# Two transformer blocks on one core: steps divided at trips between engines, retention between MoBA's halves, w_out in the order RWKV, retention, MoBA

## The chip, the core and the metric

The kernel runs on one core of a Trainium2 chip. The metric is the device time of one execution, in microseconds. A run gives one time; the profile comes from one profiled execution of the same program. TensorE is called PE in the rows, VectorE DVE, ScalarE ACT, GpSimd POOL and SyncE SP; the last three also issue DMAs, each on a queue of its own.

## What is computed

Two blocks on x of 256 tokens by 2048, in fp32. The first mixes tokens by three groups of heads that share one input projection and one output projection, and ends in a convolutional gated FFN. The second is a differential attention over 256 own and 256 context tokens beside a pooled branch, and ends in an MLP. Each norm is modulated by vectors that come from matrix products of `c`.

```python
mod = (c_act @ w_ada[l] + b_ada[l])[:, None, :]
sh1, sc1, g1, sh2, sc2, g2 = jnp.split(mod, 6, axis=-1)
h = rms_norm(x, norm_mix[l]) * (1.0 + sc1) + sh1
x = x + g1 * hybrid_mixer(h, w_in[l], w_out[l], ...)
...
proj = h @ w_in
ro = retention_chunkwise(rq, rk, rv)
rwkv_out = rwkv7_time_mix(rw[..., :c1], rw[..., c1:c2], ...)
moba_out = moba_attention(mq, mk, mv)
mixed = jnp.concatenate([ret_out, rwkv_out, moba_out], axis=-1)
return mixed @ w_out
...
s = jnp.einsum('bhqd,bhkd->bhqk', qi, k) * scale
p = jax.nn.softmax(s, axis=-1).reshape(B, ATTN_HEADS, 2, Q_BLOCK, Lk)
a = p[:, :, 0] - lam * p[:, :, 1]
```

There are 4 heads of retention, 8 of RWKV, 8 of MoBA and 8 of the differential attention. Queries and keys of the latter are normed and turned by an axial rope before the scores.

## The kernel before, in words

The file is a planner that writes one list of steps, and five functions that turn this list into the instructions of each engine in the same order. **Products** (`products`, L1708 to L1716) make up most of TensorE's work: activations and weights are split in a high and a low part, and three matmuls of 128x512 give one product. One call is six such matmuls, for one token tile and two k tiles. After every call the planner runs `advance` (L375): a tick. A projection of 512 columns has 16 ticks, and the kernel has 1760 in all. Weights come in raw tiles of 1 MB on SP's queue (L1545), for each half of which ACT rounds a high part (L2035) and DVE subtracts a low one (L2293).

**Streams.** All that is not a product is a generator, registered by `stream` with a period: every so many ticks `advance` runs it to its next `yield`, and the steps it emits then stand behind the product just emitted, on every engine that has a part in them. So the list is fixed in advance; `need(key)` (L381) runs the streams without any products until a key is there, and what it emits has no product over it. Streams are the modulations (`modulations`, L513: half tiles of 0.5 MB of w_ada and w_mod, loaded on ACT's queue into three slots and reduced by one DVE instruction each, L2317), `rwkv`, `moba`, `retention`, the norms and the attention.

**The first block.** `first_modulation` (L498) loads 32 tiles of w_ada and reduces each on DVE before anything else; then the norm's rows are scaled and turned (L1706), and the codes and three projections of RWKV follow as ticks 1 to 64. Ticks 65 to 208 are six projections of MoBA (half 0: heads 0 to 3; half 1: heads 4 to 7) and then three of retention. Each projection is parked through `staging_mix` (L2074) to memory, and the streams load it back from there. The chains of `rwkv`, `moba` and `retention` lie under these ticks. From tick 209 on, `w_out` runs in the order of k pairs 2 to 7, 0, 1: RWKV (2, 3), MoBA (4 to 7), retention (0, 1); `take_mixed` (L1053) loads each pair behind the store of its group, and `after_mixers` (L1091) takes retention's pairs ahead of tick 221, by `need`.

**The second block.** `norms` (L1215) scales and turns the rows under the projection of the context's keys. `attention` (L1254) has two streams, `prepare` (load, norm, rope and turn of a head's queries and keys, period 3) and `attend` (period 1), which does for each head and each of two query tiles the scores, the softmax, the mix of the two maps, the turn of `da_probs` and the values, one tile behind the other.

A norm or a softmax goes from DVE to ACT for a root or an exponential and back to DVE. Before, such a chain is one step: DVE waits for ACT within it, and everything behind it in DVE's order waits too.

Of the kernel before, what the change touches and what calls it, by code (L numbers as in the profile page):

```python
# [14 lines left out]
P = 128  # L15
SEQ = 256
# [89 lines left out]
class Signals:  # L106


    def __init__(self, sem):
# [23 lines left out]
        self.pair_free = [sem("pair_free0"), sem("pair_free1")]  # L133

        self.ada_row, self.mod_used = sem("ada_row_added"), sem("mod_row_added")
        self.mod_col = sem("mod_columns")
# [29 lines left out]
        self.da_v, self.da_a, self.da_t = sem("da_v"), sem("da_a"), sem("da_t")  # L166
# [43 lines left out]
class Banks:  # L210
# [13 lines left out]
    def release(self, n, point):  # L224
        self.free[n] = point

# [18 lines left out]
class Weights:  # L245
# [64 lines left out]
    def taken(self, at, point):  # L310
        self.free[at] = point
        self.used += 1
        while self.made < self.used + SPLIT_SLOTS - 1 and (self.blocks or self.loaded or self.block):
            self._make()


def plan_block(nc, ctx, ins, out, m, s):
# [13 lines left out]
    spare = Banks([psum[:, b, :] for b in range(4, 8)], never)  # L331
# [82 lines left out]
    def emptied(turn):  # L414

        pairs.release(turn, tick(s.pair_free[turn]))
        return pairs.free[turn]
# [80 lines left out]
    def first_modulation():  # L498
        for part in range(2):
            for k in range(KT):  # L500
                b = part * KT + k
                n, slot, landed = W.load(w_ada[b], D)
                added = tick(s.ada_row)
                step("ada_row", slot=slot, row=c_rows[:, :, :].rearrange("p h n -> p (h n)"),
                     bias=mod_b["ada"][:, b:b + 1], dst=mod_cols[:, part, k:k + 1], landed=landed,
                     silu_in=silu_of["rows"], cols_in=cols_in)
                W.raw_free[n].append(added)
                W.whole += 1
        cols_of["mix"] = (mod_cols[:, 1, :], mod_cols[:, 0, :])
        step("mod_scale", dst=mod_cols[:, 1, :], norm=col["norm_mix"], last=added, plus=1.0)  # L510
        tok["mix"] = tick(s.mod_col)

    def modulations():  # L513
        for _ in range(MOD_SLOTS - 1):
# [32 lines left out]
    def inverse_rms(which, summed):  # L547
        v, done = base(s.rms_v, 3)
        step("inverse_rms", r=m.rms[:, which, :], sums=sums[:, which, :, :], summed=summed, v=v, root=tick(s.rms_a))
        return done  # L550
# [50 lines left out]
    W.add(ins["w_in_codes"], [0], k_full, RW_CODES)  # L601
# [2271 lines left out]
```

How the kernel before makes its waits and increments, by code:

```python
    def wait_ge(self, sem, value):  # L182
        if value > self.seen.get(id(sem), 0):
            self.seen[id(sem)] = value
            self.engine.wait_ge(sem, value)
# [1351 lines left out]
    def vector_rows(loads, free, **_):  # L1537
        w.wait_ge(*free)
        for row, src in loads:
            e.dma_start(row, src.to_broadcast([P, MOD_COLS])).then_inc(s.vec_in, 16)
# [1 line left out]
    def raw_load(slot, src, n, free, **_):  # L1542
        for used in free:
            w.wait_ge(*used)
        e.dma_start(slot, src).then_inc(s.raw_in[n], 16)
# [1 line left out]
    def branch_load(j, src, free, parked, **_):  # L1547
        for done in free:
            w.wait_ge(*done)
        for stored in parked:
            w.wait_ge(*stored)
        e.dma_start(m.gates[:, j, :, :], src).then_inc(s.branch_in[j], 16)
# [1 line left out]
    def out_store(dst, x, ready, **_):  # L1554
        w.wait_ge(*ready)
        e.dma_start(dst, x).then_inc(s.out_stored, 16)
# [1 line left out]
    def end(stored, **_):  # L1558
        w.wait_ge(*stored)
# [17 lines left out]
    def gate_out(copied, store, **_):  # L1577
        w.wait_ge(*copied)
        e.dma_start(store.rearrange("a (k p) -> (a k) p", p=P), m.gate_t[:, :]).then_inc(s.gate_stored, 16)
# [1 line left out]
    def norm_features(feat, hi, lo, rounded, on_pool, **_):  # L1581
        if on_pool:
            w.wait_ge(*rounded)
            e.tensor_tensor(lo, feat, hi.bitcast(F32), ALU.subtract).then_inc(s.norm_lo_p, 1)
# [1 line left out]
    def rw_tables(free, loads, **_):  # L1586
        for done in free:
            w.wait_ge(*done)
        for dst, src in loads:
            e.dma_start(dst, src).then_inc(s.rw_tables_in, 16)
```

## Time and profile before

| | |
|---|---|
| median of 3 runs | 3269.37 us (3262.74 to 3273.07) |
| the profiled execution | 3271.96 us |
| its span | 3270.2 us |
| TensorE busy | 2859.5 us (87%) |
| DVE busy | 2260.0 us (69%) |
| ACT busy | 1352.1 us (41%) |
| DMA, mean over the span | 224 GB/s |
| chain that ended last | PE 65%, DVE 17%, DMA 9%, ACT 5%, issue 3% |

The rows are read so: an engine's idle time stands in brackets behind the instruction that ended it, with what that instruction had waited for. Matmuls are pipelined, so that their durations overlap, and the distance between two starts is what one costs. Idle time of an engine that nobody waits for costs nothing.

### The profile page before, as it was taken

Reading aid. Unit: us, or ns where it says so; the run is one execution under the profiler, and the core shown is the slowest. Engines: PE = TensorE matmul, PEld = TensorE weight load, DVE = VectorE, ACT = ScalarE, POOL = GpSimd, SP = SyncE. Lnnn points to the kernel's source line nnn. Section 1 sums busy time; section 2 is a strip of 40 time slices with the busy share of each in tenths; the row PEclk is TensorE's granted clock in tenths of the full one; section 3 lists DMA queues with packets and bytes.
Section 4 is the critical chain, followed back from the end, with each engine's and each line's share of the span. In section 5 each row is a group of like instructions: output and inputs, shape, how many; then the busy total and the mean of one; then the engine's idle time right before and its main releaser. Section 6 shows DMA issues by size and latency. Waiting matters only on the chain.

```text
span 3270.2 us, 32921 instructions
## 1 busy us (share of the span) xinstructions
PE 2859.5 (87%) x12732; PEld 2298.8 (70%) x12732; DVE 2260.0 (69%) x3091; ACT 1352.1 (41%) x1676; POOL 136.4 (4%) x200
## 2 busy tenths in 40 slices
PE   0588979858899899999877998877998999999999
PEld 0466868736677777777656886665877788888887
DVE  6777578656699797777776667777555665556656
ACT  1333243323544444444445444444434444434443
POOL 0100010010000000000001001110000000000000
PEclk9999989978999999999998999988999999999999
DMA  9796466567567676777746886554654555555554
GB/s 360 289 343 243 169 226 214 169 210 288 202 241 250 233 257 238 258 262 267 262 166 219 313 292 215 199 175 163 226 218 154 193 181 184 189 181 189 184 181 154
DMA packets 140252, 732.22 MB, mean 224 GB/s; under 512 B 17408, under 2 KB 19264, under 8 KB 78784
## 3 DMA queue, kind: packets, MB, share of 16 engines
q1 hardware_dynamic: 73248, 505.05, 42.6%
q10 hardware_dynamic: 56416, 189.23, 17.1%
q0 software_dynamic: 10432, 35.83, 3.3%
q8 instruction: 101, 1.65, 0.2%
q14 instruction: 55, 0.45, 0.0%
HBM read 708.57 MB, written 21.47 MB: 223 GB/s over the span
## 4 chain that ended last, share of the span: by engine, by line
PE 65%; DVE 17%; DMA 9%; ACT 5%; issue 3%; POOL 1%; ACTq 0%; SPq 0%; DVEq 0%; POOLq 0%
PE psum L1714 19%; PE psum L1715 19%; PE psum L1716 19%; DVE w_lo L2293 4%; DVE mod_raw L2317 3%; PE psum L1706 3%; DMA raw<-w_ada 2%; DMA mod_raw<-w_ada 2%; ACT w_hi L2035 2%; PE psum L1805 1%; DVE ff_y L2293 1%; DVE raw L2317 1%; DVE mod_rest L2317 1%; DVE da_qk L2293 1%; DMA c_rows<-c 1%
## 5 line engine op out<-in xcount | busy, mean ns | idle before, releaser
L2293 DVE TENSOR_TENSOR w_lo<-raw,w_hi 128x1024 fp32r<-128x1024 f32 (+1 forms) x880 | 1070.3, 1223 | 622.8 <-ACT w_hi L2035 617.8
L2035 ACT ACTIVATE w_hi<-raw 128x1024 fp32r<-128x1024 f32 (+1 forms) x880 | 921.6, 1055 | 922.3 <-PE psum L1716 874.8
L1714 PE MATMUL psum<-w_hi,act_a_hi 128*128 128x512 f32 (+1 forms) x2016 | 834.4, 414 | 72.9 <-DVE w_lo L2293 50.4
L1715 PE MATMUL psum<-w_lo,act_a_hi 128*128 128x512 f32 (+1 forms) x2016 | 811.0, 402 | 0.0
L1716 PE MATMUL psum<-w_hi,act_a_lo 128*128 128x512 f32 (+1 forms) x2016 | 809.7, 402 | 0.0
L1714 PEld LDWEIGHTS psum<-w_hi,act_a_hi 128*128 128x128 f32 x2016 | 390.9, 194 | 169.5 <-DVE w_lo L2293 59.4
L1716 PEld LDWEIGHTS psum<-w_hi,act_a_lo 128*128 128x128 f32 x2016 | 390.1, 194 | 91.9
L1715 PEld LDWEIGHTS psum<-w_lo,act_a_hi 128*128 128x128 f32 x2016 | 391.6, 194 | 83.2
L1714 PE MATMUL psum<-w_hi,act_b_hi 128*128 128x512 f32 x640 | 264.1, 413 | 0.0
L1716 PE MATMUL psum<-w_hi,act_b_lo 128*128 128x512 f32 x640 | 256.9, 401 | 0.0
L1715 PE MATMUL psum<-w_lo,act_b_hi 128*128 128x512 f32 x640 | 256.9, 401 | 0.0
L2317 DVE CUSTOM_DVE_ANT_0 mod_raw<-mod_raw,c_rows 128x1024 f32<-128x1024 f32 x160 | 195.1, 1220 | 26.1 <-DMA mod_raw<-w_ada 16.2
L1714 PE MATMUL psum<-w_hi,r_hi 128*128 128x512 f32 x512 | 203.3, 397 | 0.0
L1716 PE MATMUL psum<-w_hi,r_lo 128*128 128x512 f32 x512 | 202.3, 395 | 0.0
L1715 PE MATMUL psum<-w_lo,r_hi 128*128 128x512 f32 x512 | 202.1, 395 | 0.0
L1714 PE MATMUL psum<-w_hi,g_hi 128*128 128x512 f32 x352 | 149.1, 423 | 35.5 <-DVE ff_y L2293 27.0
L1714 PEld LDWEIGHTS psum<-w_hi,act_b_hi 128*128 128x128 f32 x640 | 123.8, 193 | 38.1 <-issue 11.8
L1715 PE MATMUL psum<-w_lo,g_hi 128*128 128x512 f32 x352 | 145.3, 413 | 0.0
L1716 PE MATMUL psum<-w_hi,g_lo 128*128 128x512 f32 x352 | 144.9, 412 | 0.0
L1716 PEld LDWEIGHTS psum<-w_hi,act_b_lo 128*128 128x128 f32 x640 | 123.2, 192 | 29.1
L1715 PEld LDWEIGHTS psum<-w_lo,act_b_hi 128*128 128x128 f32 x640 | 123.5, 193 | 25.9
L2317 DVE CUSTOM_DVE_ANT_0 mod_raw<-mod_raw,c_rows,mod_b_mod 128x1024 f32<-128x1024 f32 x96 | 123.6, 1288 | 0.4 <-DMA mod_raw<-w_mod 0.4
(435 smaller groups left out, 2788.9 us busy)
## 6 DMA issues: line engine op xcount, KB each, us to landing
raw<-w_ff SPq DMA_DIRECT2D x128, 1024.0 KB, 4.8
mod_raw<-w_mod ACTq DMA_DIRECT2D x192, 512.0 KB, 5.4
raw<-w_ffn_up SPq DMA_DIRECT2D x88, 1024.0 KB, 6.5
raw<-w_in SPq DMA_DIRECT2D x80, 1024.0 KB, 6.1
mod_raw<-w_ada ACTq DMA_DIRECT2D x128, 512.0 KB, 5.3
raw<-w_ffn_down SPq DMA_DIRECT2D x44, 1024.0 KB, 6.7
raw<-w_ada SPq DMA_DIRECT2D x32, 1024.0 KB, 5.8
raw<-w_in_moba SPq DMA_DIRECT2D x24, 1024.0 KB, 7.0
```

The source lines that it names most:

```text
L1706: return e.transpose(out, src, m.ident[0:src.shape[0], 0:src.shape[0]])
L1714: e.matmul(out, act.hi[:, k0 + k, rows], hi[:, k, :], start=first and k == 0, stop=False)
L1715: e.matmul(out, act.hi[:, k0 + k, rows], lo[:, k, :], start=False, stop=False)
L1716: done = e.matmul(out, act.lo[:, k0 + k, rows], hi[:, k, :], start=False, stop=last and k == PART_KT - 1)
L1805: done = e.matmul(b[:, h, :], u.big[left][:, h, :], u.big[right][:, h, :], start=True, stop=True)
L2035: e.activation(hi, src, ACT.Copy).then_inc(s.w_hi, 1)
L2293: return e.tensor_tensor(out, a, b, op)
L2317: return e.tensor_tensor_reduce(out, slot, row, 1.0, bias, ALU.mult, ALU.add, dst)
```

## The change

**The start.** `first_modulation` is gone. A stream `first_quarters` loads the same 32 tiles in four quarters of eight into four slots of their own (two of `x_res`, the staging buffer, the modulations' slots) on SP's queue, and after each quarter makes the features of four k tiles. `opened` runs the codes and the first two projections of RWKV side by side in three pairs of PSUM banks, 12 ticks for each quarter; the third follows as ticks 49 to 64. The root of the first norm is taken at the start, RWKV's mask tables are loaded early, and the modulations begin after the first quarter, every fourth tick (before: every second) until tick 64.

**The middle.** The steps of RWKV's norms, of retention's norm and of MoBA's softmax are divided where they go to another engine, with a `yield` between. Retention's three projections stand between MoBA's halves, `w_out` runs its pairs as 2, 3, 0, 1, 4 to 7, and `after_mixers` takes MoBA's pairs 6 and 7. MoBA's head 4 waits for the second half to be parked, which is now tick 208.

**The second block.** The inverse root of the norms is divided, and the fence ahead of the norm is the sum in place of the root. In the attention each query tile has a stream of its own, with buffers and semaphores of its own; a third stream does the outputs; the squares go to ACT, the queries' weight is folded into the rope tables once, and each head's rope is two multiplies by the sines and one by the cosines. A head takes 14 ticks of the order where it took 15.

```diff
-    first_modulation()
-    mods = stream(modulations(), 2)
-    normed_activation(rows, 0, "mix", act_a, None, [r])
-
...
+    def first_quarters():
+
+        slots = [x_res[:, 0, :], x_res[:, 1, :], park.staging[:, :, :, :].rearrange("p b t n -> p (b t n)"),
+                 m.mod_raw[:, 0:2, :].rearrange("p b n -> p (b n)")]
+        quarter = KT // 4
+        tiles = [(part, qd * quarter + n) for qd in range(4) for part in range(2) for n in range(quarter)]
...
+            free[n] = tick(s.ada_row)
+            step("ada_row", slot=slots[n], row=c_rows[:, :, :].rearrange("p h n -> p (h n)"),
+                 bias=mod_b["ada"][:, b:b + 1], dst=mod_cols[:, part, k:k + 1], landed=landed.popleft(),
+                 silu_in=silu_of["rows"], cols_in=cols_in)
+            load(n)
+            if i == quarter:
+                W.ahead()
+            if (i + 1) % (2 * quarter):
+                yield
+                if i % (2 * quarter) in (2, 5):
+                    yield
+                continue
...
+    rw_start = []
+    quarters = stream(first_quarters(), 1)
+    need("quarter0")
+    mods = stream(modulations(), 4)
...
+    def opened(act, plans):
...
+        for quarter in range(4):
+            need(f"quarter{quarter}")
+            for (banks, free, turn), (width, dst, c0) in zip(held, plans):
...
@@ -901,7 +991,10 @@
 
 
 
-    def retention(pair, buffer, parked, start):
+    def retention(pair, buffer, parked):
+        while f"big{pair}" not in tok:
+            yield
+        start = tok[f"big{pair}"]
...
             spare.release(turn, od)
-        v, done = base(sv, 6)
-        root, gated = base(sa, 2)
-        step("ret_norm", pair=pair, u=u, v=v, loaded=loaded, od=od, a0=root)
+        v, summed = base(sv, 3)
+        step("ret_norm", pair=pair, u=u, v=v, od=od)
         yield
+        a0, gated = base(sa, 2)
+        step("ret_root", pair=pair, u=u, summed=summed, loaded=loaded)
+        yield
+        v, done = base(sv, 3)
+        step("ret_scale", pair=pair, u=u, v=v, a0=a0)
         yield
         bank, free, turn = spare.take()
         turned, c = tick(st), tick(sa)
...
+    mods[1] = 2
     for q in range(2):
         stream(rwkv(q, rw_parked), RW_PERIOD, q)
     mb_q = MB_WIDTH // NW
@@ -1042,9 +1167,9 @@
         tok[f"moba_parked{half}"] = [park.product(act_a, [proj_mb], (j * mb_q + half) * NW) for j in range(3)]
         if half == 0:
             stream(moba(mix_scope, rw_start), 1)
-    ret_parked = [park.product(act_a, [proj_ret], j * NW) for j in range(3)]
-    for pair in range(RET_HEADS // 2):
-        stream(retention(pair, rw_big[pair], ret_parked, need(f"big{pair}")), 2, pair)
+            ret_parked = [park.product(act_a, [proj_ret], j * NW) for j in range(3)]
+            for pair in range(RET_HEADS // 2):
+                stream(retention(pair, rw_big[pair], ret_parked), 2, pair)
 
     m.mix_in = park.staging[:, :, :, :].rearrange("p b t n -> p (b t n)").rearrange(
...
-    for key, pairs_of in (("rwkv0", (2,)), ("rwkv1", (3,)), ("moba", (4, 5, 6, 7))):
+    for key, pairs_of in (("rwkv0", (2,)), ("rwkv1", (3,)), ("ret0", (0,)), ("ret1", (1,)), ("moba_half", (4, 5))):
...
         def after_mixers():
-            take_mixed("ret0", (0,))
-            take_mixed("ret1", (1,))
+            take_mixed("moba", (6, 7))
             mix_scope.close()
-            done = [act_a.ready[0], act_a.ready[1]]
+            done = [act_a.ready[0], act_a.ready[1], act_a.ready[7]]
             step("x_load", rows=x_res[:, :, :], src=as_tiles(ins["x"]), free=done)
             return residual_buffers(scope, "g1", tick(s.x_in, 16), done)
 
-        x_summed = residual_product(act_a, 2, after_mixers, [2, 3, 4, 5, 6, 7, 0, 1])
+        x_summed = residual_product(act_a, 2, after_mixers, [2, 3, 0, 1, 4, 5, 6, 7])
     x_done = inverse_rms(2, x_summed)
...
-    prepare, attend = attention(attn_scope, fence, [*qkv_parked, *ctx_parked])
-    stream(prepare, 3)
-    stream(attend, 1)
+    prepare, attend, outputs = attention(attn_scope, fence, [*qkv_parked, *ctx_parked])
+    stream(prepare, 2, 1)
+    for t in range(TT):
+        stream(attend[t], 2, t)
+    stream(outputs, 2)
```

SP's queue at the start, before (the 32 tiles of w_ada, then the weights of the codes and projections):

```order
L1540 DMA c_rows<-c 128x1024 x2
L1545 DMA raw<-w_ada 128x2048 x32
L1545 DMA raw<-w_in_codes 128x1792 x4
L1545 DMA raw<-w_in_rkv 128x2048 x12
L1545 DMA raw<-w_in_moba 128x2048 x24
L1545 DMA raw<-w_in_ret 128x2048 x12
```

and in the change, at the last tiles of w_ada (`x_res`, `staging_mix` and `mod_raw` are the four slots):

```order
L1709 DMA raw<-w_in_codes 128x1792
L1704 DMA x_res<-w_ada 128x2048
L1704 DMA staging_mix<-w_ada 128x2048
L1704 DMA mod_raw<-w_ada 128x2048
L1709 DMA raw<-w_in_rkv 128x2048 x6
L1709 DMA raw<-w_in_moba 128x2048 x12
```

Weights that stood behind the last tile of w_ada now stand between its tiles: ten blocks are ahead of the last one, and a slot is given back by the DVE instruction that reads it.

TensorE between tick 220 and tick 221 of `w_out`, before (L1867 to L1877 are retention's scores and values, L1706 the turns of its output, `x_res` and `rows_in` its buffers):

```order
L1716 MATMUL psum<-w_hi,act_a_lo 128x512
L1867 MATMUL psum<-x_res 128x256
L1868 MATMUL psum<-x_res 128x128
L1875 MATMUL psum<-x_res 128x128
L1876 MATMUL psum<-x_res 128x128
L1877 MATMUL psum<-x_res 128x128
L1875 MATMUL psum<-rows_in 128x128
L1876 MATMUL psum<-rows_in 128x128
L1877 MATMUL psum<-rows_in 128x128
L1706 MATMUL psum<-ident,x_res 128x128 x4
L1706 MATMUL psum<-ident,rows_in 128x128 x4
L1714 MATMUL psum<-w_hi,act_a_hi 128x512
```

and in the change, head 7 (L1870 turns, L2070 MoBA's scores, L2087 its values; the last row is tick 221):

```order
L1870 MATMUL psum<-ident,mb_qkv 128x128 x4
L2070 MATMUL psum<-mb_qk_t 128x256 x2
L1870 MATMUL psum<-ident,mb_scores 128x128 x4
L2087 MATMUL psum<-mb_qk_t,mb_v 128x256 x2
L1878 MATMUL psum<-w_hi,act_a_hi 128x512
```

Retention's chain has moved ahead of tick 208, and in its place stand MoBA's head 7 as shown, the same four rows for head 6 ahead of it, and the last two of them for head 5.

DVE at the same place in the change, from the scores of head 7 on (ISA L2488 is the reduction of a modulation tile and the reading of its sum):

```order
L2473 SCALAR_TENSOR_TENSOR mb_scores<-mb_dist,psum 128x256 x2
L2479 TENSOR_REDUCE mb_max<-mb_scores 128x2
L2470 TENSOR_SCALAR mb_max<-mb_max 128x2
L2488 ISA mod_raw,mod_half<-mod_raw,c_rows,mod_b_ada 128x1024
L2488 ISA mod_half 128x1
```

Three such tiles stand between the maximum of a head's scores and its reciprocal; before, retention's steps had such tiles between them at this place.

## Rows read from the trace of the kernel before

**Rows 1.** Timeline of TensorE (start, us, engine line, tile, [idle before <- what ended it]).

```profile
172.92 0.79 PE L1714 MATMUL psum<-w_hi,act_a_hi 128*128 128x512 f32 x1 [7.91 <-DVE w_lo L2293]
...
231.43 0.39 PE L1714 MATMUL psum<-w_hi,act_a_hi 128*128 128x512 f32 x1
...
235.86 0.40 PE L1715 MATMUL psum<-w_lo,act_a_hi 128*128 128x512 f32 x1
```

**Rows 2.** Busy times by stretch: each engine, granted clock, DMA share, GB/s.

```profile
0.00:107.00 107.00, 0.00 (x0) 0.00 (x0) 76.75 (x71) 10.35 (x20) 0.90 (x5) 1.00 0.94 363
...
664.50:737.60 73.10, 33.04 (x128) 24.69 (x128) 34.03 (x59) 20.14 (x26) 12.14 (x20) 0.74 0.55 193
...
1690.00:1762.00 72.00, 45.11 (x167) 33.93 (x168) 43.32 (x63) 31.92 (x57) 3.12 (x3) 0.79 0.47 165
...
1990.00:2298.00 308.00, 246.26 (x1077) 188.44 (x1076) 229.74 (x519) 144.88 (x211) 29.02 (x42) 0.91 0.53 182
```

**Rows 3.** Timeline of DVE, first and last tile of w_ada.

```profile
15.37 2.35 DVE L2317 CUSTOM_DVE_ANT_0 raw<-raw,c_rows,mod_b_ada 128x2048 f32<-128x2048 f32 x1 [15.37 <-DMA raw<-w_ada]
...
103.01 2.35 DVE L2317 CUSTOM_DVE_ANT_0 raw<-raw,c_rows,mod_b_ada 128x2048 f32<-128x2048 f32 x1
```

**Rows 4.** Timeline of ACT: the projection that ends with tick 64 is parked.

```profile
231.71 1.03 ACT L2074 ACTIVATE staging_mix<-psum 128x1024 f32<-128x1024 f32 x1 [1.69 <-DVE mod_cols L2317]
```

**Rows 5.** DMA from 0 to 107 us in 40 slices.

```profile
GB/s 52 374 390 310 430 423 420 322 413 395 331 398 328 377 407 190 325 358 417 417 429 420 410 426 346 395 340 273 349 377 224 380 404 331 380 420 417 364 402 356
```

**Rows 6.** Timeline of TensorE, the waits of ticks 65 to 208.

```profile
432.76 0.69 PE L1706 MATMUL psum<-ident,rw_mu 128*128 128x128 f32 x2 [7.44 <-DVE rw_mu L2293]
...
455.03 0.66 PE L1706 MATMUL psum<-ident,mb_scores 128*128 128x128 f32 x4 [2.18 <-DVE mb_scores L2293]
...
465.78 1.12 PE L1706 MATMUL psum<-ident,mb_qkv 128*128 128x128 f32 x4 [5.59 <-DMA mb_qkv<-proj_mb]
...
638.18 0.69 PE L1706 MATMUL psum<-ident,rw_mu 128*128 128x128 f32 x2 [6.48 <-DVE rw_mu L2293]
```

**Rows 7.** Timeline of TensorE, from tick 208 to tick 221.

```profile
675.31 0.76 PE L1714 MATMUL psum<-w_hi,act_a_hi 128*128 128x512 f32 x1 [11.11 <-issue]
...
697.09 1.11 PE L1706 MATMUL psum<-ident,x_res 128*128 128x128 f32 x4 [8.29 <-DMA x_res<-const_ret_decay]
...
737.63 0.77 PE L1714 MATMUL psum<-w_hi,act_a_hi 128*128 128x512 f32 x1 [7.35 <-DVE act_a_lo L2293]
```

**Rows 8.** Groups of 540 to 640 us, four heads of MoBA (count | busy us, mean ns).

```profile
L1906 PE MATMUL psum<-mb_qk_t 128*128 128x256 f32 x16 | 4.2, 387 | 0.0
...
L1923 PE MATMUL psum<-mb_qk_t,mb_v 128*128 128x256 f32 x12 | 3.3, 397 | 0.0
...
L2302 DVE SCALAR_TENSOR_TENSOR mb_scores<-mb_dist,psum 128x256 f32<-128x256 f32 x8 | 3.0, 416 | 0.1
...
L2308 DVE TENSOR_REDUCE mb_max<-mb_scores 128x2 f32<-128x512 f32 x4 | 2.7, 686 | 0.1
```

**Rows 9.** DMA issues of the page: KB each, median us from issue to landing.

```profile
mod_raw<-w_ada ACTq DMA_DIRECT2D x128, 512.0 KB, 5.3
```

**Rows 10.** Timeline of DVE in the bare stretch: two modulation tiles.

```profile
687.70 1.29 DVE L2317 CUSTOM_DVE_ANT_0 mod_raw<-mod_raw,c_rows,mod_b_ada 128x1024 f32<-128x1024 f32 x1 [2.49 <-DMA mod_raw<-w_ada]
...
691.89 1.28 DVE L2317 CUSTOM_DVE_ANT_0 mod_raw<-mod_raw,c_rows,mod_b_ada 128x1024 f32<-128x1024 f32 x1 [1.65 <-DMA mod_raw<-w_ada]
```

**Rows 11.** Timeline of TensorE, norm of the second block.

```profile
1742.59 1.11 PE L1706 MATMUL psum<-ident,norm_attn_scratch 128*128 128x128 f32 x4 [12.68 <-DVE norm_attn_scratch L2299]
```

**Rows 12.** Groups of TensorE, 1990 to 2298 us (busy | idle before, releaser).

```profile
L1706 PE MATMUL psum<-ident,da_probs 128*128 128x128 f32 x64 | 14.4, 365 | 59.9 <-DVE da_probs L2302 59.9
```

**Rows 13.** Groups of DVE, 1990 to 2298 us.

```profile
L2293 DVE TENSOR_TENSOR da_swapped<-da_qk,rope_sin 128x32 f32<-128x32 f32 x112 | 12.0, 183 | 0.0
...
L2299 DVE TENSOR_SCALAR da_probs<-da_probs,da_softmax 128x512 f32<-128x512 f32 x16 | 7.7, 480 | 0.0
...
L2293 DVE TENSOR_TENSOR da_swapped<-da_qk 128x768 f32<-128x768 f32 x7 | 6.7, 952 | 0.0
```

More of the change, by code:

```diff
@@ L225, in release, with add @@
         self.free[n] = point
+    def add(self, banks, point):
+        self.banks += banks
+        self.free += [point for _ in banks]
 class Act:
@@ L414, in emptied @@
     def emptied(turn):
+        if turn == 2:
+            read = tick(s.pair_free[2])
+            spare.add([psum[:, 4, :], psum[:, 5, :]], read)
+            return read
         pairs.release(turn, tick(s.pair_free[turn]))
@@ L496, in gate_vector @@
         yield
[L498 to L511, printed above, removed]
     def modulations():
+        while "mix_normed" not in tok:
+            yield
         for _ in range(MOD_SLOTS - 1):
@@ L637, in __init__, with to @@
             self.n = 0
-        def product(self, act, dst, c0, width=NW, func=ACT.Copy):
+        def to(self, dst, c0, width=NW, func=ACT.Copy):
             b = self.n % 2
@@ L1350, in attend @@
-                tok[f"attended{h}"] = prod
-                v, normed = base(s.da_v, 5)
-                root = tick(s.da_a)
-                step("da_out_norm", v=v, root=root, d=d)
+                yield
+                for m_ in range(2):
+                    bank, free, turn = spare.take()
+                    prod = tick(dt)
+                    v, scaled = base(dv, 2)
+                    e = tick(da)
+                    step("da_scores", t=t, m_=m_, q_t=q_t, k_t=k_t, bank=bank, free=free, prepared=prepared,
+                         prod=prod, v=v)
+                    spare.release(turn, e)
@@ new lines, in attend @@
+                yield
+                while h >= 1 and f"out{h - 1}" not in tok:
+                    yield
+                bank, free, turn = spare.take()
+                prod, d = tick(dt), tick(dv)
+                step("da_values", t=t, bank=bank, free=free, c_a=c_a, vv=vv, prod=prod,
+                     on_free=tok[f"out{h - 1}"] if h >= 1 else never)
+                spare.release(turn, d)
+                a_t_free[0] = prod
+                tok[f"attended{h}_{t}"] = prod
+                tok[f"valued{h}_{t}"] = d
@@ L1354, in attend, with outputs @@
+        def outputs():
+            for h in range(DA_HEADS):
+                while not all(f"valued{h}_{t}" in tok for t in range(TT)):
+                    yield
+                v, summed = base(s.do_v, 3)
+                step("da_out_norm", v=v, valued=[tok[f"valued{h}_{t}"] for t in range(TT)], lam_in=lam_in)
                 yield
+                root = tick(s.do_a)
+                step("da_out_root", summed=summed)
                 yield
+                v, normed = base(s.do_v, 2)
+                step("da_out_scale", v=v, root=root)
```

452 lines of the change are left out of this document (286 added, 166 removed).

## Prediction

> **What bounds the kernel now.** I read the page first, then a table of stretches, then for each stretch the engine's rows that end TensorE's waits. TensorE works strictly in program order. A tick is six 128x512 matmuls, and 19 steps from start to start in an undisturbed row of them take 4.43 us, so a tick is 1.40 us [rows 1]. The 1760 ticks are then about 2464 of the 3270 us. The rest is where a change of order can act, and the stretches differ [rows 2]: until 107 us TensorE has nothing to do, while DMA is busy at 0.94. Between 664.5 and 737.6 us TensorE is busy for 33 of 73 us. Between 1990 and 2298 us it is busy for 246 of 308, at a granted clock of 0.91, with DVE at 230. So no one engine bounds the kernel. The start is bounded by DMA, the projections by TensorE with single waits, retention's tail and the attention by chains that go from engine to engine. MLP, gates and FFN keep their order and I cost them at nothing: what covers their weights and splits are the same products as before.
>
> The profiled execution took 3271.96 us, 2.6 above the median of the runs shown (3269.37). I sum against it and take 2.6 off at the end. A measurement of this kernel can tell about 0.3% from no change, 9.8 us.
>
> **1. The start, to the end of tick 64: -41 us.** Before, the 32 tiles of w_ada land one behind the other: first used at 15.37, last at 103.01, so 31 steps of 2.83 us [rows 3]. TensorE starts behind that, and tick 64 ends at 231.7 [rows 4]. Now products run quarter by quarter under the loads. On SP's queue ten weight blocks of about 1 MB stand ahead of the last w_ada tile, so it comes at 103 + 10 x 2.83 = 131, and with the 0.6 MB of tables that now load early at about 133. Behind it come 2.35 for the tile and about 6 for features and splits of one quarter, 12 ticks (16.8), some 2.5 (an estimate) for a clock not yet granted in full, and 16 ticks of the third projection (22.4): 183. Before, DVE was held at the mixing of the codes for a load, which TensorE saw as 7.91 us [rows 1]; its place in the order is the same, and I keep it: 191, a gain of 41. Bounds: w_ada slots are freed by DVE on a queue where weights wait behind them, and DVE has 32 x 2.35 = 75 us of tiles besides the splits and features; if the two take turns, I estimate 12 more (-28). If the loads go at the better slices of their row, 410 to 430 GB/s [rows 5] against a mean of 363 [rows 2], they are done about 10 earlier (-51). I take the nearest rows, the steps of 2.83.
> The Trainium skill's page HBM Reference, Specifications (TRN2), says that a core streaming alone measures about 425 GB/s; by it the 42 tiles of about 1.05 MB would take 104 us and the last come near 117 instead of 133, so 16 us more gain. The trace agrees in single slices and not in the mean.
>
> **2. Ticks 65 to 208: -12 us.** Dividing the norm of RWKV's output gives its chain two more ticks at each of its trips. TensorE waited 7.44 and 6.48 us there, two of its three largest waits [rows 6]; I take 12 of the 14. Waits for MoBA's loads (5.59, on POOL's queue behind RWKV's loads) and scores (2.18) [rows 6] go, -7. Heads 4 to 7 leave this stretch with about 12 us of TensorE's small matmuls (4.2 and 3.3 for its two larger groups in four heads, [rows 8]). Against this, retention comes in: its turn waits for the decay table as it did (8.29 [rows 7], with a smaller one of 2.7, 11), and its matmuls add 8 (33 us busy in its stretch [rows 2] less 16.8 of ticks, half of that the lower clock). -12 -7 -12 +11 +8 is -12. Bounds: -3 (RWKV's DVE work is the same and only the place of the wait changes: most of the 12 lost) and -20 (retention's tables land in time).
>
> **3. From tick 208 to tick 221: +37 us.** This part speaks against the change. Before, it is retention's chain that lies bare: 11.11 until the first product of w_out, single waits of 8.29 and 7.35 [rows 7], 73.1 in all [rows 2]. Now MoBA's second half is projected last, and heads 4 to 7 (which ran under retention's products) come behind tick 208, with 12 ticks of w_out to cover them where there were 48. First product: the rest of head 3, retention's scale and store and seven modulation tiles stand ahead of it in the order, and TensorE waits for them: about 32 instead of 11 (bounds 20 and 45). Ticks 209 to 220 with heads 4 and 5 between them: 16.8 plus 10 of small matmuls and half clock, 27. Then nothing covers the end of head 5, head 6 and head 7, 2.6 heads, with seven to eight modulation tiles for each on DVE. Per head, DVE does 2 x 0.416 + 0.686 + 0.7 for the head itself [rows 8] and eight tiles at 1.3 [rows 10], 12.6; that is the lower bound, 13. A tile needs 5.3 us to land [rows 9] and 1.3 to be used, on three slots, so 2.2 each and 18 per head when loads set the pace. I take 16.5, between them, since in the bare stretch no weights load once their slots are full: 2.6 x 16.5 = 43. Last, the store, the load of pairs 6 and 7 and their split, about 8 as in the wait of 7.35. 32 + 27 + 43 + 8 = 110, against 73. Bounds +20 and +60: tiles 4.2 us apart, as at 687.70 and 691.89 where a weight load ran beside them [rows 10], would cost more, and that is a rival.
>
> **4. Norms between the blocks: -13.** TensorE stood 12.68 us at the second block's norm rows [rows 11], in a stretch of which it was busy for 45 of 72 [rows 2]. The sum of squares is now a step of its own, the fence no longer waits for the inverse root, and ten ticks of products lie over the chain. I take off this wait and no other. Bounds -6 and -16 (with some of the smaller ones).
>
> **5. Attention: -42.** 308 us for eight heads is 38.5 each, of which 59.9 us in 16 waits is TensorE standing for da_probs [rows 12], 7.5 a head. The other 31.0 are 15 ticks (21.0) and 10 of small matmuls and lower clock. The order now has a head every 14 ticks; that ticks lie elsewhere saves nothing by itself, so the gain is what goes of the waits. The two query tiles get chains of their own, 4 ticks from scores to the turn for one and 6 for the other. On DVE, per head: 16 multiplies of 0.107 (112 for seven heads, [rows 13]) become 2 of about 0.42; the square of 0.952 goes to ACT, which is busy for 145 of 308 [rows 2] and covers it; two scalings of 0.480 go; the multiplies by the cosines and by the norms' weights are fewer, -0.9. That is 3.7 of 28.7 per head, 25 behind. TensorE then has 29.6 a head and DVE 25, so TensorE leads by 4.6 where it led by 2.3, and two chains fill each other's gaps. I let 18 of the 59.9 stay. Bounds: -20 (two thirds stay, each chain as long as now) and -60 (all go).
>
> **Sum.** -41 -12 +37 -13 -42 = -71: 3272 becomes 3201 in the profile, and 2.6 less is 3198.
>
> **The rivals.**
> *Attention stays bound by its chains.* The waits move from da_probs to another trip (scores, values, ACT's exponentials), part 5 gives nothing: 3198 + 42 = 3240. For it: DVE and TensorE lie only 4.6 apart in a head. Against it: DVE loses 3.7 a head whatever happens. 0.17.
> *The tail is short and attention comes near TensorE's own time.* Tail +23 (13 per head and first product at 26), attention -60: 3198 - 14 - 18 = 3166. 0.17.
> *The start's loads keep the better slices.* If the mean of 363 comes from waits for slots and not from the memory, four own slots raise it, and the start gives 51: 3188. By the skill's rule above it would be 3182. 0.08, since 0.94 of the DMA engines' time is busy already.
> *The change does not do what it says at the start:* the slots and DVE take turns such that tick 64 comes no earlier than by 10 us: 3198 + 31 = 3229. 0.06.
> *Slower: modulation tiles in the bare tail.* Twenty-five tiles (six ahead of the first product, 19 behind tick 220) at 4.2 us are 105, with 16 for the heads' own chains, 27 of ticks and 8 at the end: 156, so +83 instead of +37. With the other parts in the middle that is 3244, still faster. It turns the sign where the other four together give less than 83; at their lower bounds (28 + 3 + 6 + 20 = 57) it is 3295. For it: SP's weights do load for a while after tick 208. Against it: 16 blocks of w_out wait for slots that only products free. 0.07, about half of it slower.
>
> **How the numbers follow.** The forecast has 0.45; its own parts, put together as independent, give about 30 either way, 3168 to 3228. The range takes in both larger rivals and the tail's price with the rest as forecast: 3150 to 3245. Below lie the joint good ends (0.09), above the joint bad ones (0.11). Faster than 3259.6 has 0.92; within 9.8 has 0.04 (tail dear and attention without gain); slower has 0.04, the last rival with the others near their low bounds.
>
> **What would show it.** Right: last use of w_ada near 133 us with products running before it; tick 64's store at 191 (not above 203); the waits for rw_mu gone; TensorE's idle time between the last projection's store and the full row of w_out about 60, ended by mb_scores and mod_raw; the wait for norm_attn_scratch under 3; da_probs' sum of waits under 30 and a head every 32 us. Wrong: a tail above 130 or under 90, or a store of tick 64 after 210, or a head of the attention still at 38.

## The result and the profile after

The change takes 3236.3 us (median of 4 runs, 3227.3 to 3238.76) against 3269.43 before (4 runs): a ratio of 0.9896, with a 95% interval of 0.9871 to 0.9921. It is faster by about 33 us where 71 were forecast. The time lies in the range that was given, near its upper end.

Where the time went is read at moments that both programs have: the parkings of the same projections by ACT. Timeline of ACT in the kernel before (the end of tick 64 is in [rows 4]): the last projection ahead of w_out, the second block's last projection ahead of the attention's stretch, and the last one inside it.

```profile
664.24 1.02 ACT L2074 ACTIVATE staging_mix<-psum 128x1024 f32<-128x1024 f32 x1 [1.67 <-PE psum L1716]
...
1955.86 1.02 ACT L2074 ACTIVATE staging<-psum 128x1024 f32<-128x1024 f32 x1 [1.67 <-PE psum L1716]
...
2332.55 1.03 ACT L2074 ACTIVATE staging<-psum 128x1024 f32<-128x1024 f32 x1 [1.66 <-PE psum L1716]
```

The same moments in the change, with tick 64 first:

```profile
200.39 1.03 ACT L2239 ACTIVATE staging_mix<-psum 128x1024 f32<-128x1024 f32 x1 [1.68 <-PE psum L1880]
...
634.02 1.00 ACT L2239 ACTIVATE staging_mix<-psum 128x1024 f32<-128x1024 f32 x1
...
1951.95 1.03 ACT L2239 ACTIVATE staging<-psum 128x1024 f32<-128x1024 f32 x1 [1.68 <-PE psum L1880]
...
2297.71 1.03 ACT L2239 ACTIVATE staging<-psum 128x1024 f32<-128x1024 f32 x1 [1.66 <-PE psum L1880]
```

| stretch | before | change | difference | forecast |
|---|---|---|---|---|
| start to the end of tick 64 | 231.7 | 200.4 | -31 | -41 |
| tick 64 to tick 208 | 432.5 | 433.6 | +1 | -12 |
| tick 208 to tick 221 | 73.4 | 114.1 | +41 | +37 |
| tick 221 to 1955.86 (1951.95) | 1218.2 | 1203.8 | -14 | -13 |
| attention, to 2332.55 (2297.71) | 376.7 | 345.8 | -31 | -42 |
| rest of the span | 937.7 | 939.3 | +2 | 0 |

**The start.** Timeline of DVE in the change: the first w_ada tile, the end of the fifth, the first split of weights, the sixth tile, the last.

```profile
25.08 2.34 DVE L2488 CUSTOM_DVE_ANT_0 x_res<-x_res,c_rows,mod_b_ada 128x2048 f32<-128x2048 f32 x1
...
34.17 0.08 DVE L2488 DVE_READ_ACCUMULATOR2_ANT mod_cols<- 128x1 f32 x1
...
46.75 2.09 DVE L2464 TENSOR_TENSOR w_lo<-raw,w_hi 128x896 fp32r<-128x896 f32 x2 [10.22 <-ACT w_hi L2200]
...
50.49 2.35 DVE L2488 CUSTOM_DVE_ANT_0 x_res<-x_res,c_rows,mod_b_ada 128x2048 f32<-128x2048 f32 x1
...
141.86 2.34 DVE L2488 CUSTOM_DVE_ANT_0 mod_raw<-mod_raw,c_rows,mod_b_ada 128x2048 f32<-128x2048 f32 x1
```

The first tile is used at 25.08 (15.37 before, [rows 3]), since the norm's root and the rows' scaling now stand ahead of it. After the fifth, DVE stands 10.22 us for the first weight block, which SP had behind nine w_ada tiles (the row names ACT, which rounds the block first and had waited for its load until 45.77), while the quarter's other three tiles lie behind that split in DVE's order. From 50.49 on DVE goes from one instruction to the next, apart from 2.6 us at the end of each quarter, and the last tile is used at 141.86 where 133 was forecast.

**The bare stretch.** Timeline of TensorE in the change, its longer waits between tick 208 and tick 221; the last row is tick 221 (737.63 before, [rows 7]).

```profile
646.05 1.12 PE L1870 MATMUL psum<-ident,x_res 128*128 128x128 f32 x4 [15.78 <-DVE x_res L2464]
...
658.85 1.12 PE L1870 MATMUL psum<-ident,mb_scores 128*128 128x128 f32 x4 [10.08 <-DVE mb_scores L2464]
...
701.78 1.11 PE L1870 MATMUL psum<-ident,mb_scores 128*128 128x128 f32 x4 [10.21 <-DVE mb_scores L2464]
...
718.18 1.12 PE L1870 MATMUL psum<-ident,mb_scores 128*128 128x128 f32 x4 [8.92 <-DVE mb_scores L2464]
...
736.38 1.11 PE L1870 MATMUL psum<-ident,mb_scores 128*128 128x128 f32 x4 [10.71 <-DVE mb_scores L2464]
...
748.14 0.77 PE L1878 MATMUL psum<-w_hi,act_a_hi 128*128 128x512 f32 x1 [7.89 <-DVE act_a_lo L2464]
```

Heads 6 and 7 take 16.4 and 18.2 us each (from 701.78 to 718.18 to 736.38), by the turn of their probabilities; 16.5 was the figure of the forecast. The first product of w_out starts at 662.17.

**Ticks 65 to 208 and the norms.** Busy times from tick 64 to tick 208, before and in the change (TensorE, its weight loads, DVE, ACT, GpSimd, then the mean granted clock, DMA share and GB/s):

```profile
231.70:664.24 432.54, 384.02 (x2086) 318.94 (x2084) 310.82 (x552) 149.60 (x239) 38.96 (x63) 0.93 0.61 213
200.39:634.02 433.63, 387.21 (x2069) 318.67 (x2067) 307.80 (x545) 137.35 (x208) 34.91 (x57) 0.92 0.62 215
```

TensorE is idle for 48.5 and 46.4 us of these. Of TensorE's waits for rw_mu, 18.7 us before (the two largest in [rows 6]), 9.2 are left; the norm's wait of 12.68 [rows 11] is 3.11. Groups and timeline of TensorE in the change:

```profile
L1870 PE MATMUL psum<-ident,rw_mu 128*128 128x128 f32 x32 | 6.8, 323 | 9.2 <-DVE rw_mu L2464 9.2
```

```profile
1759.72 1.11 PE L1870 MATMUL psum<-ident,norm_attn_scratch 128*128 128x128 f32 x4 [3.11 <-DVE norm_attn_scratch L2470]
```

**Attention.** Groups of TensorE in the change, 1950 to 2300 us. The wait for da_probs fell from 59.9 [rows 12] to 17.4, as forecast (18), and one for da_qk, which was 3.9, is now 21.8: a head's turn stands two ticks behind its rope.

```profile
L1870 PE MATMUL psum<-ident,da_probs 128*128 128x128 f32 x64 | 10.4, 286 | 17.4 <-DVE da_probs L2473 17.4
...
L1870 PE MATMUL psum<-ident,da_qk 128*128 128x128 f32 x48 | 8.3, 318 | 21.8 <-DVE da_qk L2464 21.8
```

Busy times of the attention's stretch, before and in the change, in the same columns:

```profile
1955.86:2332.55 376.69, 311.06 (x1346) 239.46 (x1345) 270.32 (x588) 177.62 (x249) 37.16 (x54) 0.92 0.55 190
1951.95:2297.71 345.76, 300.30 (x1346) 230.25 (x1345) 244.44 (x439) 177.83 (x252) 37.18 (x54) 0.97 0.60 207
```

Of the 31 us, 20 are idle time of TensorE (65.6 to 45.5). The other 11 are its busy time: the same 1346 matmuls at a mean granted clock of 0.97 in place of 0.92.

### The profile page after: what moved, and what is told of

It is laid out like the page before. It is cut to its first block and busy times, and to the rows that moved or that the text cites. A ratio compares the mean times of both kernels' runs of the same rounds, so it can differ in the third digit from the quotient of the medians.

```text
span 3237.0 us, 32828 instructions
## 1 busy us (share of the span) xinstructions
PE 2868.3 (89%) x12732; PEld 2298.4 (71%) x12732; DVE 2229.9 (69%) x2950; ACT 1345.3 (42%) x1675; POOL 130.3 (4%) x196
## 5 line engine op out<-in xcount | busy, mean ns | idle before, releaser
L2488 DVE CUSTOM_DVE_ANT_0 mod_raw<-mod_raw,c_rows 128x1024 f32<-128x1024 f32 x160 | 194.9, 1219 | 25.0 <-DMA mod_raw<-w_ada 17.4
L2488 DVE CUSTOM_DVE_ANT_0 mod_raw<-mod_raw,c_rows,mod_b_mod 128x1024 f32<-128x1024 f32 x96 | 123.6, 1288 | 1.8 <-DMA mod_raw<-w_mod 1.7
```

Of the source, the lines that this page charges most:

```text
L2488: return e.tensor_tensor_reduce(out, slot, row, 1.0, bias, ALU.mult, ALU.add, dst)
```

## The experiments

All are compared with runs of the kernel before on the same chip (medians 3261 to 3263 us there), so ratios are what is compared; the change's is 0.9896, and 0.01 is 33 us. Each starts from the change unless it says otherwise.

**e1_old_order.** The order of the projections and of w_out as before.

```diff
...
-            ret_parked = [park.product(act_a, [proj_ret], j * NW) for j in range(3)]
+    ret_parked = [park.product(act_a, [proj_ret], j * NW) for j in range(3)]
...
-        x_summed = residual_product(act_a, 2, after_mixers, [2, 3, 0, 1, 4, 5, 6, 7])
+        x_summed = residual_product(act_a, 2, after_mixers, [2, 3, 4, 5, 6, 7, 0, 1])
```

> The change with one part undone: MoBA's six projections stand together again, then retention's three, and w_out runs its pairs as 2 to 7, 0, 1; the rest of the change stays. Theory (the move of MoBA's second half to the end is what costs, 114 us from tick 208 to tick 221 against 73 before): that stretch comes back to 70 to 80 us, ticks 65 to 208 take 420 to 434, and the whole 3185 to 3205. Rival (the new order buys about as much under ticks 65 to 208 and behind as it loses in the tail): ticks 65 to 208 take 450 or more, and the whole stays at 3225 to 3245.

Measured: 3199.68 us, ratio 0.9808 [0.9771, 0.9845], 29 us less than the change. From the parking at 637.49 to tick 221 it takes 71.8 us, as before. Timeline of TensorE:

```profile
647.47 0.76 PE L1878 MATMUL psum<-w_hi,act_a_hi 128*128 128x512 f32 x1 [10.02 <-issue]
...
699.66 1.11 PE L1870 MATMUL psum<-ident,x_res 128*128 128x128 f32 x4 [9.05 <-DVE x_res L2464]
...
709.25 0.77 PE L1878 MATMUL psum<-w_hi,act_a_hi 128*128 128x512 f32 x1 [6.87 <-DVE act_a_lo L2464]
```

The theory holds for the tail. Two things were not as expected: ticks 65 to 208 take 438 us, more than in either kernel, and the stretch behind gives 10 of the 42 us back (tick 221 to the parking of the context's keys is 1003 us, 994 in the change). The modulation tiles (31 in the change's bare stretch, 11 in e1's) explain that only in part: up to the parking of the context's keys e1 does 212 and the change 210. TensorE's waits for ff_y, the rows of the FFN's norm, are 16.3 us there and 8.0 in the change, and up to the first of them e1 has 24 tiles where the change has 20; that the tiles are the cause was not tried.

**e2_tail_no_mods.** No modulation tiles while the planner waits for MoBA behind tick 220.

```diff
+    held_back = []
...
-            for t in list(streams):
+            for t in [t for t in streams if t not in held_back]:
...
+            held_back.append(mods)
             take_mixed("moba", (6, 7))
+            held_back.clear()
```

> The change, but while it waits for MoBA's last heads behind tick 220 the planner runs no modulation tiles (18 fewer there; they follow under later products). Theory (the tiles on DVE stand between a head's steps, 1.3 us each): the stretch from tick 208 to 221 shrinks from 114 to 92 to 98 us, and the whole to 3212 to 3222. Rival (the head's own chain from engine to engine sets 16 to 18 us per head): the stretch stays above 106 and the whole within 8 us of 3236. Second rival (the tiles cost as much wherever they stand): the stretch shrinks by 16 to 22 but the whole stays at 3230 or more.

Measured: 3232.26 us, ratio 0.9901 [0.9867, 0.9935], the same as the change. The stretch is 97.5 us (632.04 to 729.53), 16.6 shorter; two heads take 11.4 and 10.5 us. Timeline of TensorE:

```profile
696.17 1.12 PE L1874 MATMUL psum<-ident,mb_scores 128*128 128x128 f32 x4 [6.17 <-DVE mb_scores L2468]
...
707.55 1.12 PE L1874 MATMUL psum<-ident,mb_scores 128*128 128x128 f32 x4 [3.89 <-DVE mb_scores L2468]
...
718.02 1.12 PE L1874 MATMUL psum<-ident,mb_scores 128*128 128x128 f32 x4 [3.91 <-DVE mb_scores L2468]
...
729.53 0.77 PE L1882 MATMUL psum<-w_hi,act_a_hi 128*128 128x512 f32 x1 [7.64 <-DVE act_a_lo L2468]
```

So the tiles did set the pace there, and still the whole gains nothing, as the second rival had it. The loss comes under the FFN (7 us more up to the parking of the context's keys) and in the attention (354.5 us between 1937.02 and 2291.51, 9 more). That it is the price of the 18 tiles is not shown: two of them come up to that parking, where TensorE's waits for ff_y are 16.3 us as in e1, and seven in the attention; e1 has seven more there as well, and its stretch takes 345.5 us, no longer than the change's.

**e3_start_order.** DVE starts with the tiles; weights are requested early and split late.

```diff
-    r = inverse_rms(0, summed)
...
+            if i == quarter:
+                r = inverse_rms(0, summed)
-            if i % (2 * quarter) == 0:
+            if i % (2 * quarter) == (0 if i >= 2 * quarter else quarter):
...
-            if i == quarter:
+            if i == 0:
+                W.load_ahead()
+            if i == 2 * quarter - 2:
                 W.ahead()
```

> The change, but at the start DVE begins with the first w_ada tiles (the norm's root and the rows' scaling follow after the fourth tile), and the first four weight blocks are requested before the fifth w_ada tile and split only after the first quarter's tiles. Theory (from 25 to 146 us DVE's own order sets the start: it begins 10 us late and stands 10 us for the first weight block): first product of a quarter at about 50 us instead of 60, the store of tick 64 at 186 to 192 instead of 200, the whole 3222 to 3230. Rival (DMA sets it, 47 MB at 347 GB/s): the store of tick 64 stays at 197 or later, the whole at 3233 to 3239.

Measured: 3221.19 us, ratio 0.9871 [0.9838, 0.9904]. Timeline of DVE (the first tile, and its longest wait in the first quarter after that), of ACT (the store of tick 64), and busy times from 18 to 50 us (columns as above):

```profile
16.94 2.35 DVE L2491 CUSTOM_DVE_ANT_0 x_res<-x_res,c_rows,mod_b_ada 128x2048 f32<-128x2048 f32 x1 [16.94 <-DMA x_res<-w_ada]
...
36.31 2.35 DVE L2491 CUSTOM_DVE_ANT_0 x_res<-x_res,c_rows,mod_b_ada 128x2048 f32<-128x2048 f32 x1 [5.60 <-DMA x_res<-w_ada]
```

```profile
189.57 1.03 ACT L2242 ACTIVATE staging_mix<-psum 128x1024 f32<-128x1024 f32 x1 [1.66 <-PE psum L1883]
```

```profile
18.00:50.00 32.00, 2.63 (x10) 2.25 (x11) 23.14 (x28) 11.46 (x24) 0.00 (x0) 1.00 1.01 425
```

Tick 64 ends at 189.6 instead of 200.4, 10.8 us, which is the theory's figure; the ratio is lower by 8 us, which the two intervals don't tell from nothing. The loads' volume is the same, and from 18 to 50 us DMA moves 425 GB/s, so the 347 of the rival's sum were not all that DMA could do: the order set the start. The edit changes DVE's order and the place of four weight blocks on SP's queue together; what each gives alone was not tried.

**e4_rope_turn_later.** One yield more between rope and turn.

```diff
                 step("da_rope", v=v)
                 yield
+                yield
```

> The change with one more yield between a head's rope and its turn in the attention (a head then takes 16 ticks of the order where it took 14). Theory (the wait for da_qk, 21.8 us, is one trip that the new steps left two ticks for, while DVE has 5 to 6 us of work ahead of it): that wait falls below 8 us, the sum of da_qk and da_probs waits from 39 to 24 or less, the whole to 3218 to 3226. Rival (DVE is behind by its own load, so a wait only changes its place): the sum of both waits stays above 33 and the whole within 6 us of 3236.

Measured: 3210.07 us, ratio 0.9842 [0.9802, 0.9881], 18 us less than the change; the intervals overlap by 0.001, so the stretch is the better witness. The attention's stretch is 324.8 us (1944.65 to 2269.49) where the change has 345.8. Groups of TensorE:

```profile
L1871 PE MATMUL psum<-ident,da_probs 128*128 128x128 f32 x64 | 10.9, 297 | 12.4 <-DVE da_probs L2474 12.4
...
L1871 PE MATMUL psum<-ident,da_qk 128*128 128x128 f32 x48 | 6.5, 272 | 0.0
```

The wait for da_qk is gone and didn't turn up elsewhere as a whole: the two together went from 39 to 12 us, and 4 us more are for da_o.

**e5_norm_undivided.** RWKV's norm in one step again.

```diff
                 step("rw_norm", q=q, u=u, yc=yc, v=v)
-                yield
                 root = tick(sa)
                 step("rw_norm_root", q=q, u=u, summed=summed)
-                yield
                 v, normed = base(sv, 3)
                 step("rw_norm_scale", q=q, u=u, v=v, root=root)
+                yield
```

> The change with the norm of RWKV's output in one step again (sum, root and scale without a yield between, as before; MoBA, retention and the rest stay divided). Theory (dividing it takes DVE's wait away but pushes RWKV's chain two steps further into the next projections, so that it gives nothing between ticks 65 and 208): waits for rw_mu go from 9 to 14 to 19 us, the stretch from the store of tick 64 to that of tick 208 stays within 430 to 437 us (433.6 in the change), the whole within 8 us of the change. Rival (division gives what the waits say, 10 us): the stretch takes 441 or more, the whole 8 to 14 us more than the change.

Measured: 3231.42 us, ratio 0.9886 [0.9854, 0.9918], the same as the change. Ticks 65 to 208 take 426.3 us (199.09 to 625.35), 7 less than with the division. The tail is as long as in the change (113.4 us), and most of the 7 return behind it: 5 more up to the parking of the context's keys, 3 less from there to the attention, 5 more in it (351.2). Group of TensorE:

```profile
L1869 PE MATMUL psum<-ident,rw_mu 128*128 128x128 f32 x32 | 5.8, 284 | 0.6 <-DVE rw_mu L2463 0.6
```

The expected figure for this wait was wrong, and on the other side than the rival's: it is 0.6, not 14 to 19. So dividing is not what took the wait for rw_mu away: in the change's order it is smaller without. Timeline of DVE in the kernel before, at the first of those waits (432.76 in [rows 6]):

```profile
420.05 0.41 DVE L2305 TENSOR_REDUCE rw_small<-rw_mu 128x4 f32<-128x256 f32 x1
...
422.82 0.18 DVE L2501 RECIPROCAL rw_small<-rw_small 128x4 f32<-128x4 f32 x1 [0.50 <-ACT rw_small L2128]
...
426.18 0.08 DVE L2317 DVE_READ_ACCUMULATOR2_ANT mod_half<- 128x1 f32 x1
...
428.65 0.18 DVE L2501 RECIPROCAL rw_small<-rw_small 128x4 f32<-128x4 f32 x1 [0.27 <-ACT rw_small L2128]
...
438.38 0.42 DVE L2293 TENSOR_TENSOR rw_mu<-rw_mu 128x256 f32<-128x256 f32 x1
```

From 420.05 to 438.8 DVE works through the norms and outputs of two streams with splits and modulation tiles between. Its two waits for ACT's root in it are 0.50 and 0.27 us: that is all that dividing these steps can take away. The second wait (638.18) is alike: from 629.90 to 638.12 DVE has one wait for the root, 0.27 us.

**e6_tiles_in_turn.** One stream for both query tiles, at the same 14 ticks a head.

```diff
-        def attend(t):
+        def attend():
...
+                for t in range(TT):
+                    dv, da, dt = s.da_v[t], s.da_a[t], s.da_t[t]
...
-    for t in range(TT):
-        stream(attend[t], 2, t)
+    stream(attend, 1)
```

> The change with one stream for the attention's two query tiles, one behind the other with the distances of the kernel before (two ticks between scores, mix and turn); DVE's work, the divided steps and the head's 14 ticks stay. Theory (most of the attention's gain is DVE's shorter work and the divided norms, not the two streams): waits for da_probs 17 to 30 us, the stretch between the parkings of the last projection of values and of the last gate (346 us in the change, 377 before) 340 to 354. Rival (two chains that fill each other's gaps are what counts): waits for da_probs 40 or more, the stretch 362 or more.

Measured: 3238.86 us, ratio 0.9916 [0.989, 0.9943], an interval that takes in the change's 0.9896. The stretch is 347.9 us (1945.21 to 2293.06), where the theory had it. The two waits are 41.7 us in sum, 39.2 in the change, with the places exchanged; for da_probs alone they lie above what the theory gave and below the rival's 40. What the second stream is worth once the turn of da_qk stands later (e4) was not tried. Groups of TensorE:

```profile
L1868 PE MATMUL psum<-ident,da_probs 128*128 128x128 f32 x64 | 12.4, 324 | 35.2 <-DVE da_probs L2471 35.2
...
L1868 PE MATMUL psum<-ident,da_qk 128*128 128x128 f32 x48 | 6.8, 278 | 6.5 <-DVE da_qk L2462 6.5
```

**e9_dve_work_back.** Eight multiplies more on DVE ahead of each rope; they write to a part of the swapped tile that nothing reads then.

```diff
+        for n in range(8):
+            tt(m.sw[:, 4:6, :], m.qk[:, 0:2, :], m.cos[:, 0:2, :], ALU.mult).then_inc(pv, 1)
+            v += 1
+            w.wait_ge(pv, v)
```

> The change with DVE work added in the attention: eight more multiplies of 128x256 into an unused part of the swapped tile ahead of each head's rope, about 3.7 us per head, what the change took off DVE. Theory (the attention's gain is DVE's shorter work): of the 31 us that the stretch between the parkings of the last projection of values and of the last gate gained, 18 to 32 go again: 364 to 378 us (346 in the change, 377 before), the wait for da_qk rises from 22 to 40 or more, the whole 16 to 32 us slower than the change. Rival (DVE has room in a head, 25 of 30 us, and the divided steps made the gain): the stretch 346 to 356, the whole within 10 us of the change.

Measured: 3266.78 us, ratio 1.002 [1.0006, 1.0033] (10 runs): the whole gain of the change is gone. The stretch is 383.0 us (1943.94 to 2326.90), 37 more than the change, for 27 us of added multiplies. Groups of TensorE, and busy times of the stretch:

```profile
L1870 PE MATMUL psum<-ident,da_probs 128*128 128x128 f32 x64 | 11.0, 298 | 16.4 <-DVE da_probs L2473 16.4
...
L1870 PE MATMUL psum<-ident,da_qk 128*128 128x128 f32 x48 | 12.3, 430 | 51.2 <-DVE da_qk L2464 51.2
```

```profile
1943.94:2326.90 382.96, 312.49 (x1346) 240.64 (x1345) 271.71 (x503) 177.81 (x252) 37.18 (x54) 0.90 0.54 187
```

It is more than either theory gave. DVE is busy for 271.7 us again, as before the change (270.3), and the stretch is 6 us longer than it was then, with the divided steps and the two streams in place. What DVE does between a head's load and its turn is paid in full, with the turn two ticks behind the rope; at four (e4) it was not tried.

**e7_old_order_start_rope.** The edits of e1, e3 and e4 together.

> Three edits together: the old order of projections and of w_out, DVE's order at the start mended, and one yield more between rope and turn. Theory (the three act in places that do not touch): the gains against the change of 29, 8 and 18 us add, 3172 to 3185 where the change takes 3229 to 3236. Rival (they share DVE's time and modulation tiles come due later): 3190 or more.

Measured: 3171.39 us, ratio 0.9705 [0.9673, 0.9737], 62 us less than the change by the ratios, against the 55 of the three apart, a difference that the intervals don't tell from nothing. The gains add, as the theory had it.

**e8_e7_norm_undivided.** That run with the edit of e5 as well.

> The run before this one with the norm of RWKV's output in one step again. Theory (the division gives nothing there): within 6 us of it, and the stretch from the store of tick 64 to that of tick 208 432 to 438 us (438 in the run with the old order). Rival (it gives 10 us): 8 us or more slower. [...]

Measured: 3170.96 us, ratio 0.9705 [0.9677, 0.9732]; ticks 65 to 208 take 436.0 us, 437.4 in the run before it. Groups of TensorE in that stretch, first in e7 and then here:

```profile
L1874 PE MATMUL psum<-ident,rw_mu 128*128 128x128 f32 x32 | 6.9, 325 | 12.4 <-DVE rw_mu L2468 12.4
...
L1873 PE MATMUL psum<-ident,rw_mu 128*128 128x128 f32 x32 | 6.3, 302 | 10.8 <-DVE rw_mu L2467 10.8
```

The division of RWKV's norm gives nothing here either.

**e10_clear_early.** The run e7 with the clearing of the codes' zero rows ahead of the last quarter.

```diff
+            if quarter == 3:
+                need("mix_normed")
+                codes = rwkv_codes(rw_parked)
+                next(codes)
...
-                        stream(rwkv_codes(rw_parked[0]), 2, 1)
+                        stream(codes, 2, 1)
```

> The run with the old order, DVE's order at the start mended and the later turn, and with one more edit: the zero rows of the codes are cleared and stored ahead of the last quarter's products, 4 ticks earlier or more, so that the load of the codes doesn't wait for that store (5.85 us on POOL's queue in the change). Theory: DVE's hold at the mixing of the codes goes from 10 us to 4 to 7, the store of tick 64 comes 2 to 6 us earlier (188 to 182 to 186), and the whole stays within what a measurement can tell, 3163 to 3174. Rival (the load is late by its own 7 to 9 us): the store of tick 64 stays within 1.5 us of 188.

Measured: 3167.64 us, ratio 0.9718 [0.9696, 0.9741], the same as e7. DVE's wait fell from 8.99 us to 7.75, but tick 64 ends at 190.74, 2.5 later than in e7: the theory fails, and the rival is nearer. Whether the load alone makes the hold is not shown, since the edit moved POOL's wait instead of removing it: the load of the codes now waits 8.49 us for the store of the codes themselves (4.57 in e7, for the cleared rows), is issued at 155.49, and lands 5.8 us later. Timelines of DVE and of ACT:

```profile
161.34 0.62 DVE L2472 TENSOR_TENSOR rw_prev<-rw_prev,rw_cur 128x448 f32<-128x448 f32 x1 [7.75 <-DMA rw_mu<-rwkv_mu]
```

```profile
190.74 1.03 ACT L2247 ACTIVATE staging_mix<-psum 128x1024 f32<-128x1024 f32 x1 [2.83 <-PE psum L1888]
```

## Why the prediction was wrong, point by point

**The start** was forecast by its mechanism (products under the loads) with the wrong bound. The step that failed is "On SP's queue ten weight blocks of about 1 MB stand ahead of the last w_ada tile, so it comes at 103 + 10 x 2.83". DMA could have done that; DVE's order could not. I had added up the tiles on DVE, 75 us, and used the sum for a bound and not for the forecast. In the profile after, DVE begins 9.7 us later, stands 10.22 us in the first quarter, and is then full to the last tile, at 141.86. e3 shortens the first two; its last tile is used at 131.00, where the forecast's sum had it, and tick 64 comes 10.8 us earlier, about the difference to the forecast's 191. Behind the last tile the forecast's 58 us came as 58.5; no run shows the 2.5 us for the clock in them by itself. The better slices of the loads' row, and with them the 425 GB/s that the Trainium skill's HBM Reference, Specifications (TRN2), gives for a core alone, played no part in the change, since DVE was full first. As a mean e3 has that rate from 18 to 50 us, in agreement with the page; the kernel before had 363 over its first 107 us.

**Ticks 65 to 208**: the step that failed is "I take 12 of the 14", for waits of TensorE on rw_mu. The row named DVE as what ended them, and I took it for DVE waiting on ACT, which division could cure. DVE was working: the two waits for ACT in the burst of the first are 0.50 and 0.27 us. The waits did fall by 9.5 us (18.7 to 9.2), near the figure, but not by the division: without it they are 0.6 (e5), and in the old order 10.8 against 12.4 with it (e8, e7). So the size of this term was near by luck, and most of the 13 us that are missing lie elsewhere. MoBA's waits for loads and scores fell by 6.9, as forecast (7), and retention's waits for its decay table are 4.2 where 11 was forecast. Against that, terms that I had put at nothing grew: waits for RWKV's g_up loads by 3.7, for the splits of weights by 3.3, and the last store comes 3.7 us behind TensorE's last product. So idle time fell by 2 us where the forecast's terms make 8. And TensorE's busy time rose by 3 us where the forecast's -12 and +8 for the small matmuls make it fall by 4. My lower bound of this part, "RWKV's DVE work is the same and only the place of the wait changes", named the mechanism that I should have used; +1 lies outside even that bound. e1, with the division and the old order, has fewer us of waits here (42) than the kernel before (48) and still takes 6 us more, with a mean granted clock of 0.91 over the stretch against 0.93; whether the clock follows from the order was not tried.

**From tick 208 to tick 221** the forecast held in its sum: +37 against +41. Its parts did so less: the first product came at 28 us (32 forecast), ticks 209 to 220 took 29 (27), the 2.6 bare heads 49 (43), the end 8 (8), so that errors cancelled in part. e1 shows that this part is the change's own price, 42 us in the place and 29 in the whole. The rival that saw tiles 4.2 us apart didn't come; e2 shows that the tiles cost about 0.9 us each there (16.6 us for 18), and that leaving them for later gains nothing in the whole.

**The norms** were near: -13 against -14 for the whole stretch, with a wait of 3.11 left where I had said under 3. The wait itself gives 9.6 of that; the rest comes from smaller waits, which I had not counted, and from 2 us of TensorE's busy time.

**Attention**: the step that failed is "two chains fill each other's gaps. I let 18 of the 59.9 stay". The 18 stayed (17.4), but 21.8 came in another place, before the turn of da_qk, where the new steps leave two ticks. That is the first rival, in half: waits move to another trip. e4 gives that trip two ticks more and gets 21 us, so the total that I had forecast (-42) was within reach of the order and not of this order: e4's stretch is 52 us shorter than that of the kernel before. And the reason was wrong too: e6 takes the two chains away and loses nothing that can be told from noise, while e9 puts back DVE's work and loses all. What the change gained here came with DVE's shorter work, not with the second stream. And 11 of the 31 us are TensorE's busy time, a term that the forecast kept as it was.

Together the mis-sized terms are +10 at the start, +13 in the middle, +4 in the tail and +11 in the attention: 38 of the forecast 71. That the whole came within 4 us of the first rival's 3240 is chance, since only 11 of the 38 are the attention's.

## What to carry to other kernels

Before a wait is put down to a trip between engines, look at the releaser in the same microseconds: if it is busy without a gap, dividing the step or adding a stream gave nothing here; less work (e9, the other way round) or a later place for its reader (e4) did. Where loads, an engine's queue and its consumers take turns, add up each engine's work in its own order and let the largest sum be the forecast, not the bound. And when work is moved to a place where nothing covers it, its price can be read beforehand (4 us off here in the sum, up to 6 in its parts). For this kernel: keep the old order of MoBA and retention, start DVE with the first tile, and leave a turn four ticks behind its rope. That takes 0.9705 of the time before, against 0.9896 for the change.

## What was not expected of the hardware

Little that is the chip's and not the program's. 27 us of added multiplies cost 37 us in the attention's stretch (e9). Only 25 of them are idle time of TensorE (45.5 to 70.5). The other 12 are its busy time, 312.5 against 300.3 us for the same 1346 matmuls: the mean granted clock of the stretch is 0.90 there and 0.97 in the change. It shows most in the small matmuls that start behind a wait (mean of the turn of da_qk 430 ns, 318 in the change, 272 where nothing waits, in e4). For each us of added waiting the stretch grew by one and a half.

The other is a rate: with four weight blocks requested early, one core's loads ran at 425 GB/s from 18 to 50 us (e3), where the kernel before, with the same tiles of 1 MB one behind the other, had a mean of 363 over 107 us.
